# Carried queries as one 48-column operand and one selection matmul for the gates in a hybrid decoder layer

## The edit

The rounded part and the remainder of the carried queries go into columns 0 to 15 and 32 to 47 of one operand `qc`. The carried step multiplies it by the remainder and by the rounded part of the keys: two matmuls for each pair of heads in place of three, with 48 result rows. Rows 32 to 47 are then copied by ScalarE out of the result bank (`s_low`), VectorE adds the mask to them, and the sum takes the place of the mask in the reduction that was there. The gates' two parts lie in partitions 0 to 7 and 32 to 39 of one tensor `c_hl`; the selection matrix has its first 32 partitions again in partitions 32 to 63, and one matmul adds both parts.

```diff
+        CLOW, CPACK = 32, 48
...
         def carried_of(t, p):
-            return t[:, :, :].rearrange("p a b -> p (a b)")[:, 16 * p:16 * (p + 1)]
+            return t[:, :, :].rearrange("p a b -> p (a b)")[:, CPACK * p:CPACK * (p + 1)]
...
# GpSimd, at the start
-            for t in (q_h, q_l, qc_h, qc_l, c_h, c_l):
+            for t in (q_h, q_l, qc, c_hl):
...
+            nc.gpsimd.memset(sel[:, 528:528 + CPACK - 16].bitcast(F32), 0.0).then_inc(zeroed, 1)
...
# ScalarE
             def exp_row(t):
                 rows = 16 if t % 5 == 0 else P
+                if rows == 16:
+                    act.wait_ge(s_done, t + 1)
+                    if t:
+                        act.wait_ge(lg_done, 1)
+                    nc.scalar.activation(s_low[:, :], SC[t % 2][CLOW:CLOW + 16, :], ACT.Copy).then_inc(s_low_put, 1)
                 act.wait_ge(lg_done, t + 1)
...
-            nc.scalar.activation(sel[:, :], cst[:, 137:665], ACT.Copy).then_inc(sel_ready, 1)
+            for rows, src in ((slice(0, 32), slice(0, 32)), (slice(32, 64), slice(0, 32)), (slice(64, P), slice(64, P))):
+                nc.scalar.activation(sel[rows, 0:528], cst[src, 137:665], ACT.Copy).then_inc(sel_ready, 1)
...
# VectorE, logits(t)
+                if p < 0:
+                    dve.wait_ge(s_low_put, g + 1)
+                    nc.vector.tensor_tensor(s_low[:, :], s_low[:, :], add, ALU.add).then_inc(s_low_add, 1)
+                    dve.wait_ge(s_low_add, g + 1)
+                    add = s_low[:, :]
                 nc.vector.tensor_tensor_reduce(lg[0:rows, t % 2, :], SC[t % 2][0:rows, :], add, 1.0, FLT_MAX,
                                                ALU.add, ALU.min, minima[0:rows, t:t + 1]).then_inc(lg_done, 1)
...
# VectorE, the gates' remainder and the carried queries' remainder
-                    nc.vector.tensor_tensor(c_l[0:NH, :], fz[3], c_h[0:NH, :].bitcast(F32), ALU.subtract)\
+                    nc.vector.tensor_tensor(c_hl[CLOW:CLOW + NH, :], fz[3], c_hl[0:NH, :].bitcast(F32), ALU.subtract)\
...
-                        last = nc.vector.tensor_tensor(carried(qc_l, d, hh), t[:, :, OWN:TOK],
-                                                       carried(qc_h, d, hh).bitcast(F32), ALU.subtract)
+                        last = nc.vector.tensor_tensor(carried_low(qc, d, hh), t[:, :, OWN:TOK],
+                                                       carried(qc, d, hh).bitcast(F32), ALU.subtract)
...
# TensorE, scores(t)
                 for j in pairs:
-                    qh, ql = (carried_of(qc_h, j), carried_of(qc_l, j)) if p < 0 else (q_h[:, j, :], q_l[:, j, :])
-                    last = mm3(o, qh, ql, k_h[:, j, :], k_l[:, j, :], j == pairs[0], g == 1 and j == pairs[-1])
+                    first, end = j == pairs[0], g == 1 and j == pairs[-1]
+                    if p < 0:
+                        both = SC[t % 2][0:CPACK, :]
+                        nc.tensor.matmul(both, carried_of(qc, j), k_l[:, j, :], start=first, stop=False)
+                        last = nc.tensor.matmul(both, carried_of(qc, j), k_h[:, j, :], start=False, stop=end)
+                    else:
+                        last = mm3(o, q_h[:, j, :], q_l[:, j, :], k_h[:, j, :], k_l[:, j, :], first, end)
                 if g == 0:
-                    s = sel[:, 512:528] if p < 0 else sel[:, p * P:(p + 1) * P]
-                    nc.tensor.matmul(o, s, c_l[:, :], start=False, stop=False)
-                    last = nc.tensor.matmul(o, s, c_h[:, :], start=False, stop=True)
+                    o, s = (both, sel[:, 512:512 + CPACK]) if p < 0 else (o, sel[:, p * P:(p + 1) * P])
+                    last = nc.tensor.matmul(o, s, c_hl[:, :], start=False, stop=True)
```

More of the change, by code:

```diff
@@ L326, in hymba_layer, with carried_low @@
         y_low, y_sq, y_acc = xot[:, 0, :], xot[:, 1, :], xot[:, 2:4, :]
+        CLOW, CPACK = 32, 48
         def carried(t, d, hh):
             return t[d, :, 2 * hh:2 * hh + 2]
+        def carried_low(t, d, hh):
+            return t[d, :, CLOW + 2 * hh:CLOW + 2 * hh + 2]
         def carried_of(t, p):
-            return t[:, :, :].rearrange("p a b -> p (a b)")[:, 16 * p:16 * (p + 1)]
+            return t[:, :, :].rearrange("p a b -> p (a b)")[:, CPACK * p:CPACK * (p + 1)]
         k_s = sb("k_s", [P, 2, SEQ])
@@ L363, in hymba_layer @@
             q_h, q_l = sbt("q_h", [P, NPAIR, P], F32R), sbt("q_l", [P, NPAIR, P], F32R)
-            qc_h, qc_l = sbt("qc_h", [P, NPAIR, 20], F32R), sbt("qc_l", [P, NPAIR, 20], F32R)
-            c_h, c_l = sbt("c_h", [P, SEQ], F32R), sbt("c_l", [P, SEQ], F32R)
+            qc = sbt("qc", [P, NPAIR, CPACK + 4], F32R)
+            c_hl = sbt("c_hl", [P, SEQ], F32R)
+            s_low = sbt("s_low", [16, SEQ])
             f_mask, dist = sbt("f_mask", [P, SEQ]), sbt("dist", [P, SEQ])
@@ L373, in hymba_layer @@
         with in_turn() as sbt:
-            sel = sbt("sel", [P, 528], F32R)
+            sel = sbt("sel", [P, 528 + CPACK - 16], F32R)
             r_row = sbt("r_row", [P, SEQ + MEM])
         xp_h, xp_l = sb("xp_h", [P, 2 * NX, TOK], F32R), sb("xp_l", [P, 2 * NX, TOK], F32R)
-        sb("past_r_row", [P, 240])
+        sb("past_r_row", [P, 272])
         with in_turn() as sbt:
@@ L433, in hymba_layer @@
             "s_done", "lg_done", "p_exp", "inv_ready", "p_norm"))
+        s_low_put, s_low_add = sem("s_low_put"), sem("s_low_add")
         pt_turned, pt_hi, pt_lo, pc_put = sem("pt_turned"), sem("pt_hi"), sem("pt_lo"), sem("pc_put")
@@ L755, in _ @@
                     act.wait_ge(f_dve, 4)
-                    act.wait_ge(zeroed, 6)
-                    nc.scalar.activation(c_h[0:NH, :], fz[3], ACT.Copy).then_inc(c_hi, 1)
+                    act.wait_ge(zeroed, 5)
+                    nc.scalar.activation(c_hl[0:NH, :], fz[3], ACT.Copy).then_inc(c_hi, 1)
                 elif kind in ("K", "MK"):
@@ L789, in _ @@
                         nc.scalar.activation(q_h[d, :, hh * OWN:(hh + 1) * OWN], t[:, :, 0:OWN], ACT.Copy)
-                        last = nc.scalar.activation(carried(qc_h, d, hh), t[:, :, OWN:TOK], ACT.Copy)
+                        last = nc.scalar.activation(carried(qc, d, hh), t[:, :, OWN:TOK], ACT.Copy)
                     last.then_inc(pj_hi, 1)
@@ L1500, in scores @@
                     pe.wait_ge(c_lo, 1)
-                    pe.wait_ge(sel_ready, 1)
+                    pe.wait_ge(sel_ready, 3)
                 for j in pairs:
-                    qh, ql = (carried_of(qc_h, j), carried_of(qc_l, j)) if p < 0 else (q_h[:, j, :], q_l[:, j, :])
-                    last = mm3(o, qh, ql, k_h[:, j, :], k_l[:, j, :], j == pairs[0], g == 1 and j == pairs[-1])
+                    first, end = j == pairs[0], g == 1 and j == pairs[-1]
[5 more added lines that the diff above has]
+                        last = mm3(o, q_h[:, j, :], q_l[:, j, :], k_h[:, j, :], k_l[:, j, :], first, end)
                 if g == 0:
-                    s = sel[:, 512:528] if p < 0 else sel[:, p * P:(p + 1) * P]
-                    nc.tensor.matmul(o, s, c_l[:, :], start=False, stop=False)
-                    last = nc.tensor.matmul(o, s, c_h[:, :], start=False, stop=True)
+                    o, s = (both, sel[:, 512:512 + CPACK]) if p < 0 else (o, sel[:, p * P:(p + 1) * P])
+                    last = nc.tensor.matmul(o, s, c_hl[:, :], start=False, stop=True)
                 last.then_inc(s_done, 1)
```

## The computation

```python
# forgetting heads: c = cumsum(log_sigmoid(f_logit + b_forget)) per head
s = einsum('bhqd,bhkd->bhqk', q, k) * scale          # head dimension 64
s = s + c[..., :, None] - c[..., None, :]            # c of the keys is what differs within a row
p = softmax(where(causal, s, -inf)); o = einsum('bhqk,bhkd->bhqd', p, v)
# the other heads: the same logits minus slope * distance; with 512 tokens in blocks
# of 256 every past block is chosen, so the attention is plainly causal
```

## Where the time went without the edit

| what | before |
|---|---|
| median of 3 timed runs | 342.12 us (341.71 to 342.76) |
| profiled execution, span of the slowest core | 340.9 us |
| spans of the 8 cores in it | 336.1 to 340.9 us |
| TensorE busy (matmul) | 316.1 us, 93% |
| VectorE, ScalarE busy | 236.6 us, 205.9 us |
| read from memory | 75.72 MB |
| chain of waits: TensorE, transfers | 58%, 24% |

### Its profile

How to read it: one execution, slowest core, us unless ns; L and a number is a source line. 1 busy time by engine, 2 the same in 40 slices (tenths; PEclk the granted TensorE clock), 3 DMA queues, 4 the chain that set the end, 5 groups by cost and what they waited for, 6 DMA issues and landing times.

```text
span 340.9 us, 4995 instructions; the slowest of 8 cores (336.1 to 340.9 us)
## 1 busy us (share of the span) xinstructions
PE 316.1 (93%) x1780; PEld 236.8 (69%) x1780; DVE 236.6 (69%) x448; ACT 205.9 (60%) x363; POOL 31.1 (9%) x69
## 2 busy tenths in 40 slices
PE   0699997999999999999999989999999999999880
PEld 0367477799888689999995765996456556765540
DVE  0637656473678735567669968877398899749984
ACT  1772355544664434445547794675699998858842
POOL 3006900010010200502000000000000000000000
PEclk9999999999999999999999999999999999999997
DMA  7999483330744290322399999999999999999911
GB/s 151 314 320 312 137 250 118 123 125 0 246 115 133 87 279 11 121 63 62 88 292 304 343 327 339 330 307 301 320 313 333 337 333 314 326 330 328 339 50 31
DMA packets 21221, 76.31 MB, mean 224 GB/s; under 512 B 2379, under 2 KB 2507, under 8 KB 21197
## 3 DMA queue, kind: packets, MB, share of 16 engines
q1 hardware_dynamic: 21117, 75.73, 69.9%
q0 software_dynamic: 80, 0.26, 0.3%
HBM read 75.72 MB, written 0.26 MB: 223 GB/s over the span
## 4 chain that ended last, share of the span: by engine, by line
PE 58%; DMA 24%; ACT 7%; DVE 5%; issue 3%; SPq 1%; ACTq 0%; DVEq 0%
PE bank L1432 15%; PE bank L1434 14%; PE bank L1433 14%; DMA raw<-stream 14%; DMA more<-stream 10%; PE bank L1465 6%; ACT w_h L500 4%; DVE w_l L506 2%; PE bank L1476 2%; PE bank L1724 2%; PE bank L1725 1%; PE bank L1535 1%; PE bank L1536 1%; PE bank L1793 1%; SPq L573 1%
## 5 line engine op out<-in xcount | busy, mean ns | idle before, releaser
L506 DVE TENSOR_TENSOR w_l<-raw,w_h 128x1024 fp32r<-128x1024 f32 x56 | 68.0, 1232 | 21.7 <-ACT w_h L500 21.5
L500 ACT ACTIVATE w_h<-raw 128x1024 fp32r<-128x1024 f32 x56 | 58.3, 1054 | 11.4 <-DMA raw<-stream 7.8
L506 DVE TENSOR_TENSOR w_l<-more,w_h 128x1024 fp32r<-128x1024 f32 x40 | 47.7, 1217 | 9.1 <-ACT w_h L500 8.9
L500 ACT ACTIVATE w_h<-more 128x1024 fp32r<-128x1024 f32 x40 | 41.0, 1050 | 7.7 <-DMA more<-stream 7.2
L1432 PE MATMUL bank<-w_h,x_l 128*128 128x256 f32 x128 | 37.0, 289 | 1.8 <-DVE k_s L1066 1.8
L1434 PE MATMUL bank<-w_h,x_h 128*128 128x256 f32 x128 | 36.1, 282 | 0.0
L1433 PE MATMUL bank<-w_l,x_h 128*128 128x256 f32 x128 | 36.0, 281 | 0.0
L1432 PE MATMUL bank<-w_h,a_l 128*66 128x512 f32 x72 | 33.4, 463 | 1.5 <-DVE a_l L1250 1.3
L1433 PE MATMUL bank<-w_l,a_h 128*66 128x512 f32 x72 | 28.3, 393 | 0.0
L1434 PE MATMUL bank<-w_h,a_h 128*66 128x512 f32 x72 | 28.3, 392 | 0.0
L1432 PE MATMUL bank<-x_h,w_l 128*128 128x512 f32 x64 | 26.4, 412 | 0.0
(11 more groups left out here) (231 smaller groups left out, 725.9 us busy)
## 6 DMA issues: line engine op xcount, KB each, us to landing
raw<-stream SPq DMA_DIRECT2D x82, 512.0 KB, 10.5
more<-stream SPq DMA_DIRECT2D x48, 512.0 KB, 13.8
more_m<-stream SPq DMA_DIRECT2D x12, 512.0 KB, 14.8
cst<-consts SPq DMA_DIRECT2D x1, 364.5 KB, 9.7
h<-own SPq DMA_DIRECT2D x1, 264.0 KB
xot<-own_t SPq DMA_DIRECT2D x1, 264.0 KB, 8.4
k_s<-g_final POOLq DMA_DIRECT2D x1, 256.0 KB, 8.4
out<-h SPq DMA_DIRECT2D x2, 128.0 KB, 2.4
```

Source lines behind the costliest of these rows:

```text
L500: nc.scalar.activation(cut_slot(c)[0], entry(r), ACT.Copy).then_inc(rounded, 1)
L506: nc.vector.tensor_tensor(o_l, entry(r), o_h.bitcast(F32), ALU.subtract).then_inc(split, 1)
```

## Expected

TensorE, gapless until the eight further slots' release, then the transfer stream were taken as bounds; 342.1 - 3.0 = 339.1 us, with 0.1 us for stalls, gave 339.2 us, range 338.3 to 341.0 us.

## Timing with the edit

Faster: a run takes 0.93% less time than it did.

| what | before | after |
|---|---|---|
| median of the comparison's 6 runs each | 341.48 us (340.45 to 342.76) | 338.76 us (338.17 to 339.29) |
| ratio after to before | | 0.9907, 95% interval 0.9884 to 0.9930 |
| profiled execution, slowest core | 340.9 us | 337.4 us |
| TensorE matmuls, busy | 1780, 316.1 us | 1767, 312.9 us |
| ScalarE, VectorE busy | 205.9, 236.6 us | 208.1, 235.9 us |

The account below looks back on a forecast made before the run.

Parts of the forecast that it names:

- TensorE is the bound until the further slots are released: From about 54 us to the last value step TensorE has no gap and sets the slots' release at 166.58 us.
- 13 matmuls at 0.23 us are 3.0 us: Eight query matmuls in the carried steps and five gate matmuls leave TensorE's gapless stretch, saving 3.0 us.
- 48 result rows cost no more than 16: In the carried steps, the larger operand does not change the 512 columns that each matmul passes.
- The copy and the addition cost about 0.7 us each and find room: In each carried step, 1.4 us added on ScalarE and VectorE, mostly paid by logits ready 1.2 and 0.9 us earlier.
- The way to the other side, a longer softmax chain that stalls TensorE, at 343.2 us: VectorE's cuts held back until TensorE waits, costing 4 us with selection-matrix copies against 3.0 saved; slower by over 0.3%: chance 0.05.
- What follows the release is bound by the stream: From 200 to 280 us transfers are always busy; release about 3 us earlier moves the stream and work behind it.
- 0.1 us for small stalls: Allowance of 0.1 us added to the sum of 339.1 us, with no place in the kernel named.

Follow-up runs that it names:

- the carried half alone: Changed kernel with two gate matmuls per step put back and the copied rows placed where the logits will stand; ratio 0.9946 (0.9929 to 0.9964).
- the gates' half: Kernel before with both gate parts in one tensor, selection matrix doubled, one gate matmul per first-group step instead of two; ratio 0.9980 (0.9956 to 1.0003).

## Afterwards

### Why the prediction was right

The change takes 13 matmuls of 512 columns out of TensorE's list and adds a copy and an addition in each of two steps. The prediction made of this 339.2 us, with a range of 338.3 to 341.0 us; measured were 338.76 us against 341.48 us before in the same comparison, a ratio of 0.9907 (0.9884 to 0.9930). The main cause of the gain is that TensorE's gapless stretch became 3.23 us shorter. So the transfers into eight further ring slots, and TensorE's own remaining work with them, started 3.23 us earlier (103.31 us behind the first carried step in place of 106.54 us). What follows took as long as before: the median of the eight cores from that release to the end was 173.0 us in place of 173.3 us.

- *TensorE is the bound until the further slots are released.* Right. It has no gap from the first carried step to the release, before and after. Taking out the five gate matmuls alone shortened the stretch by 1.1 us, and the carried half alone, eight matmuls less, by 2.13 us.
- *13 matmuls at 0.23 us are 3.0 us.* Nearly right, and somewhat short. The steps that lost matmuls are together 3.06 us shorter in the traces (1.17 + 0.22 + 0.24 + 0.24 + 0.25 + 0.94). The stage gave 3.23 us. Some 0.14 us of the rest are side effects of the memory layout: with the kernel before and nothing but the tensors moved by 128 bytes the stage took 106.40 us in place of 106.54, and the four projection units with 512 columns 0.41 us less. The prediction had no such term. The mechanism is the one forecast; that the extra 0.14 us went the same way was luck.
- *48 result rows cost no more than 16.* Right: the matmuls start 0.23 us apart in both. The Trainium skill, page "TensorE: Matmul & The Clock Gate", section "Wait — 56ns, not 53.3ns?", gives the distance from start to start of warm matmuls by the number of moving columns, with 215.7 ns for 512. The trace agrees in that the wider stationary operand costs nothing. Its spacing, 0.23 us at a granted clock of 1.00, is larger than the page's, and the measured one decides.
- *The copy and the addition cost about 0.7 us each and find room.* Right. They took 0.59 and 0.68 us. Put into the kernel before without any saving, they delayed the reduction by 1.44 us, and the time stayed at a ratio of 0.9996 (0.9978 to 1.0013), with no wait on TensorE. In the changed kernel the delay in the first group is 0.27 us, since the carried logits are ready 1.17 us earlier.
- *The way to the other side, a longer softmax chain that stalls TensorE, at 343.2 us.* It did not occur. The kernel before with the added work and no saving shows the room: from 70 to 166 us VectorE was busy for 60.92 us and ScalarE for 48.07 us of 96 us. The prediction took both for little over half busy. For VectorE that was low: it had 10.84 us of 15 us in one of the two stretches read, and there was room all the same. What the added copies of the selection matrix cost ahead of the stage was not measured by itself.
- *What follows the release is bound by the stream.* Right as far as the start of the stream goes, and incomplete. In the changed kernel with that start alone held back by 2.94 us, and all matmuls still saved, the time was back at 0.9996 (0.9976 to 1.0016) of before. But TensorE is nearly as tight there: in the changed kernel its waits behind the release come to 1.6 to 4.0 us on the eight cores. With 13 matmuls put back behind the release, 2.95 us of work, the waits fell from a median of 1.4 us (the kernel before with its tensors moved, on the same chip) to 0.4 us, with under 0.6 us left on six of eight cores. The later transfers stayed 2.6 to 3.0 us late to the last one, as the queue waits for slots that TensorE gives back. The ratio was 0.9959 (0.9923 to 0.9994): about half of the gain was gone, though the interval leaves the share wide open. The prediction's sum did not need this second bound, because the change takes its matmuls out ahead of both.
- *0.1 us for small stalls.* None were seen in this stage.

The absolute time came out 0.4 us below the prediction. The sum had started from 342.12 us, and the kernel before measured 341.48 us in the comparison, 0.6 us less. Against that the two medians differ by 2.7 us, where 2.9 us were forecast.

### What to carry to other kernels

When one engine is gapless up to the event that opens the door for a saturated stream, work removed ahead of that event is worth its full spacing, and the same work behind it may be worth less, here about half by a rough measure; look for that event (here the last value step, for which the transfer queue waits) before weighing a saving. Two passes with different stationary operands over the same moving data can be one when their columns fit side by side, at the price of an addition elsewhere: ask whether the engine that gets the addition has room at that place. And where cores start a stage up to 3 us apart, measure from a mark inside the stage: the intervals here repeated within 0.16 us, where the times of whole runs scatter by 1 to 4 us.

### What the runs showed of the hardware

- The place of the operands in the on-chip memory changes the spacing of matmuls slightly. With activations, keys and values 128 bytes further on and the same instructions, a unit of 24 matmuls of 512 columns took 5.46 us in place of 5.56 (0.228 against 0.232 us each), while many units of 256 columns became some hundredths of a us longer. The changed kernel and the carried half, which have the same places, show the shorter units too (5.46 to 5.47 us for this one); the gates' half, which keeps the old places, does not. Why 128 bytes matter stays open.
- A copy of 16 rows by 512 from the result bank on ScalarE took 0.59 us and the addition on VectorE 0.68 us, and the reductions over 16 rows and over 128 rows of 512 both took 0.68 us: the number of rows did not matter.
